# A mixture-of-experts layer in fp32: up biases by a one-hot matmul, Silu read from PSUM, y evicted by ScalarE, b_down added by dense gates

## The diff under test

The up biases no longer pass through DMA and broadcast for each group. All 32 rows of `b_glu` and of `b_lin` plus one are loaded in `dispatch` and kept as hi and lo halves on 64 partitions; a 64-row one-hot stationary (`pick`, written by GpSimd for each group) adds them to PSUM by one matmul at the start of each unit and block. ScalarE takes glu out of PSUM by `Silu` with scale 1.702 (the value is then 1.702 times the wanted one, and the clip becomes a minimum on the result); VectorE clips lin straight from PSUM and does one more operation for hidden. ScalarE takes y out with scale 1/1.702. For a small second block VectorE still joins the two halves. `b_down` is left out of `experts` and added once for each tile in `combine`, as a matmul of the dense gates (32 for each token) with the 32 rows of `b_down`. On TensorE the second block's code comes first, behind branches on its kind, and the first block's code follows once for all kinds. Both first x pieces are now turned together at half 8 and both second ones at half 10.

```diff
+        bias_raw, gated = sb("bias_raw", [2 * E, 2, DFF]), sb("gated_hot", [P, T, TOP_K, E])
+        expert_mod, expert_row = sb("expert_mod", [2 * E, 1]), sb("expert_row", [2 * E, GROUPS])
...
+                for c in (0, 1):
+                    for half in (0, 1):
+                        sp.dma_start(bias_raw[half * E:(half + 1) * E, c], up_biases[c]).then_inc(bias_loaded, 16)
...
+                pool.wait_ge(bias_hi, 2)
+                nc.gpsimd.tensor_tensor(up_bias[E:2 * E], bias_raw[E:2 * E], up_bias[E:2 * E].bitcast(F32), ALU.subtract).then_inc(pool_step, 1)
+                pool.wait_ge(pool_step, 3)
+                pool.wait_ge(gates_ready, 1)
+                nc.gpsimd.tensor_tensor(gated[:], hot[:].rearrange("p k t e -> p t k e"), gate[:].unsqueeze(3).to_broadcast([P, T, TOP_K, E]), ALU.mult).then_inc(pool_step, 1)
+                pool.wait_ge(pool_step, 4)
+                nc.gpsimd.tensor_tensor(gated[:, :, 0:2], gated[:, :, 0:2], gated[:, :, 2:4], ALU.add).then_inc(pool_step, 1)
+                pool.wait_ge(pool_step, 5)
+                nc.gpsimd.tensor_tensor(dense_gate[:], gated[:, :, 0], gated[:, :, 1], ALU.add).then_inc(pool_step, 1)
...
+                nc.gpsimd.tensor_scalar(group_hot[:], expert_row[:], expert_mod[:], None, ALU.is_equal).then_inc(pool_step, 1)
...
+                act.wait_ge(bias_loaded, 64)
+                nc.scalar.activation(bias_raw[:, 1], bias_raw[:, 1], ACT.Copy, bias=1.0).then_inc(lin_shifted, 1)
+                act.wait_ge(lin_shifted, 1)
+                for c in (0, 1):
+                    nc.scalar.activation(up_bias[:, c], bias_raw[:, c], ACT.Copy).then_inc(bias_hi, 1)
...
+                v.tensor_scalar(expert_column[:], columns[:, 0:1].to_broadcast([P, 2 * E]), float(E - 1), None, ALU.min).then_inc(column_spread, 1)
...
+                nc.tensor.matmul(ps_e[0:2 * E, 0:P], expert_column[:], ident[:], start=True, stop=True).then_inc(groups_turned, 1)
...
+    SWISH_MAX = ALPHA * LIMIT / (1.0 + math.exp(-ALPHA * LIMIT))
...
+                def pick_expert(s):
+
+                    nc.gpsimd.tensor_copy(pick[:], group_hot[:, bass.ds(s, 1)].to_broadcast([2 * EXPERTS, P])).then_inc(picked, 1)
+                    nc.gpsimd.tensor_copy(pick_small[:, 0:SMALL], group_hot[:, bass.ds(s, 1)].to_broadcast([2 * EXPERTS, SMALL])).then_inc(picked, 1)
+
                 def store(s):
 
                     second = second_at(pool, s)
+                    pool.wait_ge(y_stored, 32 * (s + 1))
...
-                def spread_up(s):
-
-                    pool.wait_ge(up_bias_loaded, 32 * (s + 1))
-                    pool.sem_inc(pool_waited, 1)
-                    nc.gpsimd.partition_broadcast(bias_g[:], bias_g[0:1, :]).then_inc(up_spread, 1)
-                    nc.gpsimd.partition_broadcast(bias_l[:], bias_l[0:1, :]).then_inc(up_spread, 1)
-
-                def spread_down(s):
-                    pool.wait_ge(down_bias_loaded, 16 * (s + 1))
-                    pool.sem_inc(pool_waited, 1)
-                    nc.gpsimd.partition_broadcast(bias_d[:], bias_d[0:1, :]).then_inc(down_spread, 1)
...
-                def sigmoid(s, c, nb, turns):
-                    act.wait_ge(clipped, 2 * s + c + 1)
-                    if turns or c:
-                        act.wait_ge(swished, 2 * s + c)
-                    nc.scalar.activation(sig[:, 0:nb], glu[:, 0:nb, c * 512:c * 512 + 512], ACT.Sigmoid, scale=ALPHA).then_inc(sig_done, 1)
...
+                def take_glu(s, c, bank, nb, small, done, first):
+
+                    cols = slice(c * 512, c * 512 + 512)
+                    act.wait_ge(half_done, done)
+                    if not first:
+                        act.wait_ge(hid_done, 2 * s - 1 + c)
+                    if small:
+                        nc.scalar.activation(swish[:, 0, cols], ps_u[bank][:, 0], ACT.Silu, scale=ALPHA)
+                        act.wait_ge(glu_joined, 2 * s + c + 1)
+                        nc.scalar.activation(swish[0:SMALL, 1, cols], swish[0:SMALL, 1, cols], ACT.Silu, scale=ALPHA).then_inc(swished, 1)
+                    else:
+                        nc.scalar.activation(swish[:, 0:nb, cols], ps_u[bank][:, 0:nb], ACT.Silu, scale=ALPHA).then_inc(swished, 1)
+
+                def take_down(s, c, bank, nb, small, done):
+
+                    act.wait_ge(y_stored, 32 * (s + 1))
+                    act.wait_ge(half_done, done)
+                    blocks = slice(0, 1 if small else nb)
+                    nc.scalar.activation(y[:, blocks, c * 512:c * 512 + 512], ps_u[bank][:, blocks], ACT.Copy, scale=1.0 / ALPHA).then_inc(y_act, 1)
...
-                def take(to, c, bias, bank, nb, small, sem, before, cols=None):
-
-                    columns = slice(c * 512, c * 512 + 512)
-                    cols = columns if cols is None else cols
+                def take_glu(s, c, bank, small, done, first):
+
                     if small:
-                        v.tensor_tensor(to[0:SMALL, 1, cols], ps_u[bank][0:SMALL, 1], bias[0:SMALL, columns], ALU.add).then_inc(sem, 1)
-                        v.tensor_tensor(to[:, 0, cols], ps_u[bank][:, 0], bias[:, columns], ALU.add)
-                        dve.wait_ge(sem, before + 1)
-                        v.tensor_tensor(to[0:SMALL, 1, cols], ps_u[bank][SMALL:2 * SMALL, 1], to[0:SMALL, 1, cols], ALU.add).then_inc(sem, 1)
+                        part = swish[0:SMALL, 1, c * 512:c * 512 + 512]
+                        dve.wait_ge(half_done, done)
+                        if not first:
+                            dve.wait_ge(hid_done, 2 * s - 1 + c)
+                        v.tensor_copy(part, ps_u[bank][0:SMALL, 1]).then_inc(glu_part, 1)
+                        dve.wait_ge(glu_part, 2 * s + c + 1)
+                        v.tensor_tensor(part, ps_u[bank][SMALL:2 * SMALL, 1], part, ALU.add).then_inc(glu_joined, 1)
                     else:
-                        v.tensor_tensor(to[:, 0:nb, cols], ps_u[bank][:, 0:nb], bias[:, columns].unsqueeze(1).to_broadcast([P, nb, 512]), ALU.add).then_inc(sem, 2)
-
-                def take_glu(s, c, bank, nb, small, done, units):
-
-                    g = glu[:, 0:nb, c * 512:c * 512 + 512]
+                        dve.sem_inc(glu_part, 1)
+                        dve.sem_inc(glu_joined, 1)
+
+                def take_lin(s, c, bank, nb, small, done, first):
+
                     dve.wait_ge(half_done, done)
-                    if not isinstance(s, int):
-                        dve.wait_ge(hid_done, 2 * s)
-                    dve.wait_ge(up_spread, 2 * (s + 1))
-                    take(glu, c, bias_g, bank, nb, small, unit_taken, 2 * units)
-                    dve.wait_ge(unit_taken, 2 * (units + 1))
-                    v.tensor_scalar(g, g, LIMIT, None, ALU.min).then_inc(clipped, 1)
-
-                def swish(s, c, nb):
-                    g = glu[:, 0:nb, c * 512:c * 512 + 512]
-                    dve.wait_ge(sig_done, 2 * s + c + 1)
-                    v.tensor_tensor(g, g, sig[:, 0:nb], ALU.mult).then_inc(swished, 1)
-
-                def take_lin(s, c, bank, nb, small, done, units):
-
-                    dve.wait_ge(half_done, done)
-                    if not isinstance(s, int) or c:
+                    if not first or c:
                         dve.wait_ge(hid_done, 2 * s + c)
-                    take(lin, c, bias_l, bank, nb, small, unit_taken, 2 * units, cols=slice(0, 512))
-                    dve.wait_ge(unit_taken, 2 * (units + 1))
-                    v.tensor_scalar(lin[:, 0:nb], lin[:, 0:nb], LIMIT, -LIMIT, ALU.min, ALU.max).then_inc(lin_clipped, 1)
-                    dve.wait_ge(lin_clipped, 2 * s + c + 1)
+                    if small:
+                        part = lin[0:SMALL, 1]
+                        v.tensor_copy(part, ps_u[bank][0:SMALL, 1]).then_inc(lin_joined, 1)
+                        v.tensor_scalar(lin[:, 0], ps_u[bank][:, 0], 1.0 - LIMIT, 1.0 + LIMIT, ALU.max, ALU.min).then_inc(lin_taken, 1)
+                        dve.wait_ge(lin_joined, 4 * s + 2 * c + 1)
+                        v.tensor_tensor(part, ps_u[bank][SMALL:2 * SMALL, 1], part, ALU.add).then_inc(lin_joined, 1)
+                        dve.wait_ge(lin_joined, 4 * s + 2 * c + 2)
+                        v.tensor_scalar(part, part, 1.0 - LIMIT, 1.0 + LIMIT, ALU.max, ALU.min).then_inc(lin_taken, 1)
+                    else:
+                        dve.sem_inc(lin_joined, 2)
+                        v.tensor_scalar(lin[:, 0:nb], ps_u[bank][:, 0:nb], 1.0 - LIMIT, 1.0 + LIMIT, ALU.max, ALU.min).then_inc(lin_taken, 2)
+                    dve.wait_ge(lin_taken, 4 * s + 2 * c + 2)
                     dve.wait_ge(swished, 2 * s + c + 1)
-                    v.scalar_tensor_tensor(out=hid[:, 0:nb, c * 512:c * 512 + 512], in0=lin[:, 0:nb], scalar=1.0,
-                                           in1=glu[:, 0:nb, c * 512:c * 512 + 512], op0=ALU.add, op1=ALU.mult).then_inc(hid_done, 1)
-
-                def take_down(s, c, bank, nb, small, done):
-
```

(145 more changed lines are left out.)

151 lines of the change are left out of this document (75 added, 76 removed).

## The program it belongs to

```python
logits = (h @ w_router + b_router)                  # h: (1024, 1024), 32 experts
top_val, top_idx = lax.top_k(logits, 4)
gate = softmax(top_val)
# the 4096 (token, expert) pairs are sorted by expert and packed into blocks of 128 rows
def expert_block(xblk, e):
    glu = minimum(xblk @ w_glu[e] + b_glu[e], 7.0)
    lin = clip(xblk @ w_lin[e] + b_lin[e], -7.0, 7.0)
    hid = glu * sigmoid(1.702 * glu) * (lin + 1.0)
    return hid @ w_down[e] + b_down[e]              # all matrices 1024 x 1024, fp32
out = rmsnorm(h + sum over the token's 4 pairs of gate * y, final_g)
```

## The kernel as it stood

| what | value |
|---|---|
| time, median of 3 runs | 2299.52 us |
| lowest and highest run | 2288.21 and 2304.75 us |
| the profiled execution's own time | 2252.43 us |
| its span in the trace | 2250.7 us |
| mean granted TensorE clock, share of full | 0.938 |
| PE busy | 1980.0 us (88%) |
| PEld (weight loads) busy | 1628.5 us (72%) |
| DVE (VectorE) busy | 1704.7 us (76%) |
| ACT (ScalarE) busy | 1041.3 us (46%) |
| POOL (GpSimd) busy | 593.2 us (26%) |
| bytes moved by DMA | 510.67 MB, mean 227 GB/s |

### Its profile

How to read it: one execution, slowest core, us unless ns; L and a number is a source line. 1 busy time by engine, 2 the same in 40 slices (tenths; PEclk the granted TensorE clock), 3 DMA queues, 4 the chain that set the end, 5 groups by cost and what they waited for, 6 DMA issues and landing times. The chain is left out here.

```text
span 2250.7 us, 33817 instructions
## 1 busy us (share of the span) xinstructions
PE 1980.0 (88%) x9760; PEld 1628.5 (72%) x9761; DVE 1704.7 (76%) x1759; ACT 1041.3 (46%) x1038; POOL 593.2 (26%) x383
## 2 busy tenths in 40 slices
PE   5999778799489999889999899989999999999940
PEld 4898657687367877668777678867887788778730
DVE  4111247663569999999999888999898898988837
ACT  4111225432145566655565555664465555554401
POOL 0000003100423234343433522343142232432200
PEclk9999877899589999999999999999999999999965
DMA  4110002032478889997988977997699787987447
GB/s 145 47 45 19 1 3 76 29 113 104 144 251 286 294 308 331 341 345 262 336 286 322 348 265 229 342 339 274 241 323 318 249 288 281 320 278 245 156 192 303
DMA packets 249756, 510.67 MB, mean 227 GB/s; under 512 B 22771, under 2 KB 31491, under 8 KB 247653
## 3 DMA queue, kind: packets, MB, share of 16 engines
q1 hardware_dynamic: 233712, 456.40, 58.9%
q0 software_dynamic: 14640, 48.93, 5.4%
q10 hardware_dynamic: 1348, 4.60, 0.5%
HBM read 473.10 MB, written 36.78 MB: 227 GB/s over the span
## 5 line engine op out<-in xcount | busy, mean ns | idle before, releaser
L1437 DVE TENSOR_TENSOR w_lo<-w_raw,w_hi 128x2048 fp32r<-128x2048 f32 x384 | 895.1, 2343 | 108.2 <-ACT w_hi L1338 74.1
L1338 ACT ACTIVATE w_hi<-w_raw 128x2048 fp32r<-128x2048 f32 x384 | 728.4, 1912 | 369.5 <-PE unit_ps L1593 203.9
L1595 PE MATMUL unit_ps<-w_hi,xT_hi 128*128 128x512 f32 x1024 | 416.3, 407 | 44.3 <-DVE xT_hi L1453 22.1
L1597 PE MATMUL unit_ps<-w_hi,xT_lo 128*128 128x512 f32 x1024 | 405.0, 396 | 0.0
L1596 PE MATMUL unit_ps<-w_lo,xT_hi 128*128 128x512 f32 x1024 | 404.5, 395 | 0.0
L1294 POOL PARTITION_BROADCAST glu_bias<-glu_bias x33 | 91.0, 2758 | 809.0 <-DMA lin_bias<-in_b_lin 802.8
L1595 PEld LDWEIGHTS unit_ps<-w_hi,xT_hi 128*128 128x128 f32 x1024 | 195.3, 191 | 98.1 <-issue 60.8
L1597 PEld LDWEIGHTS unit_ps<-w_hi,xT_lo 128*128 128x128 f32 x1024 | 195.3, 191 | 42.5
L1596 PEld LDWEIGHTS unit_ps<-w_lo,xT_hi 128*128 128x128 f32 x1024 | 196.0, 191 | 37.5
L1595 PE MATMUL unit_ps<-w_hi,hidT_hi 128*128 128x512 f32 x512 | 209.2, 409 | 13.1 <-DVE w_lo L1437 11.6
L1597 PE MATMUL unit_ps<-w_hi,hidT_lo 128*128 128x512 f32 x512 | 201.3, 393 | 0.0
(11 more groups left out here) (291 smaller groups left out, 3329.5 us busy)
## 6 DMA issues: line engine op xcount, KB each, us to landing
w_raw<-in_w_glu SPq DMA_DIRECT2D x128, 1024.0 KB, 5.3
w_raw<-in_w_lin SPq DMA_DIRECT2D x128, 1024.0 KB, 5.2
w_raw<-in_w_down SPq DMA_DIRECT2D x128, 1024.0 KB, 6.7
y_again<-y_rows SPq DMA_DIRECT2D x16, 1024.0 KB, 15.7
w_in_raw<-in_w_in SPq DMA_DIRECT2D x12, 512.0 KB, 4.6
va<-in_x SPq DMA_DIRECT2D x8, 512.0 KB, 4.5
w_out_raw<-in_w_out SPq DMA_DIRECT2D x8, 512.0 KB, 3.4
x_again<-in_x SPq DMA_DIRECT2D x8, 512.0 KB, 5.1
```

The costliest lines, as they stand in the source:

```text
L1338: nc.scalar.activation(wh[:, n % SLOTS], raw[:, raw_slot(n, first)], ACT.Copy).then_inc(w_hi, 1)
L1437: v.tensor_tensor(wl[:, n % SLOTS], raw[:, raw_slot(n, first)], wh[:, n % SLOTS].bitcast(F32), ALU.subtract).then_inc(w_lo, 1)
L1595: nc.tensor.matmul(out, stat_hi[:, j, k, :], wh[:, slot, kk, :], start=(k == 0), stop=False)
L1597: last = nc.tensor.matmul(out, stat_lo[:, j, k, :], wh[:, slot, kk, :], start=False, stop=(k == KT - 1))
```

## A guess before measuring

The prediction took TensorE and VectorE to share the loop's limit, with transfers close behind in one-block groups. Small-group bias matmuls +26 us, one-block gain -45 and edges +8 gave -11 us: 2288 us, range 2252 to 2320.

## On the chip

New time over old: 1.0105, so slower.

The change makes the kernel about 1% slower: 2316.47 us median after (20 runs, 2290.24 to 2337.17) against 2292.59 us before (20 runs), a ratio of 1.0105 with a 95% interval of 1.0057 to 1.0152. The forecast was 2288 us, a little faster. The ratios in this document compare only the faster runs of each kernel, those within 1.5% of its fastest, so they are not the quotients of the medians, which are over all runs.

The account below looks back on a forecast made before the run.

Parts of the forecast that it names:

- a bias matmul at 0.23 us: Expert loop, TensorE: 184 added 512-column matmuls at 0.23 us between starts, 42 us, of which 26 us on the path in small groups.
- The gain in the loop: One-block groups: VectorE stops binding, transfers follow close behind; 37.5 us for 40, less 2.5 x 18 = 45 us.
- the groups with a small block would gain nothing: Expert loop, 14 small groups: TensorE is the limit there, so a lighter VectorE gives nothing.
- the idle time shown: Expert loop, profile before the change: TensorE idle for only 57 us over 1400 us.
- VectorE as the limit of the loop: Expert loop: TensorE and VectorE share the limit; in a 40 us one-block turn VectorE is busy 38.53 us, TensorE 36.19.
- The edges: Dispatch: bias loads, ScalarE copies, longer GpSimd list, 3 us; combine: eight PSUM adds and start of gate transposes, 5 us.
- The sum: Whole kernel: 26 - 45 + 8 = -11 us, giving 2288 us.
- strongest risk: One-block groups stay near 39 us, held by transfers: 18 us back against 34 added; with delayed weight splits, 2320 us.

## Review

### Why the prediction was wrong

The forecast was 2288 us, 0.5% below the 2299.52 us known then; the kernel became 1.05% slower (interval 0.57% to 1.52%). The number lay within the range given, but the direction was wrong. The count of added matmuls was right, their price was not.

**The failing step: a bias matmul at 0.23 us.** The forecast took 184 matmuls at the usual step between starts of 512-column matmuls, 42 us in all: 26 us for the 112 in groups with a small second block, added to the sum, and 17 us inside the turns that it gave the one-block groups. They cost 112.6 us: the changed loop took 1570.6 us, and 1458.0 with only these left out. That is 0.61 us each, so 69 us in place of 26 in the groups with a small block; these 43 us alone are more than the distance from the forecast 11 us faster to the 24 us slower that came. The one-hot stationary has 64 rows (32 experts, hi and lo) and stands alone among 128-row matmuls, so each of them makes TensorE change form twice. With the same matmuls padded by zeros to 128 rows the loop took 1499.5 us and the kernel 2240.94 us, a ratio of 0.9864 to the kernel before (0.9784 to 0.9943) in place of 1.0105. That padding alone turns the sign, so the change of form, 71 us, is the main cause of the measured outcome. Doubling each 64-row matmul added 45.8 us, 0.25 us each: a 64-row matmul is not slow, going to it and back is (0.38 us for both ways). The Trainium skill, in TensorEngine Tiling (Array Packing), section Key Properties, says that a change of tiling mode drains TensorE. The runs agree that the change itself costs, 0.38 us for the way there and back. The forecast had not asked whether the new matmul had the form of its neighbours.

**The gain in the loop: a net number near the mark, by luck.** The forecast gave 45 us: 2.5 us in each of 18 one-block groups, from 40 to 37.5 us with their bias matmuls in, because transfers, seen at 339 GB/s with the DMA engines busy for a share of 0.96, were to hold them at about 38. Without bias matmuls the loop fell from 1542.8 to 1458.0 us, 84.8 us, and ran 90 us on end at 390 GB/s with TensorE full. The rate seen before was what a VectorE-bound loop asked for. A turn of the loop takes the glu and lin units of one group and the down units of the group before; from the starts of TensorE's matmuls in the traces, its mean length was:

| turns with | before, us | changed | padded to 128 rows | without bias matmuls |
|---|---|---|---|---|
| one-block groups alone (9 turns) | 40.9 | 37.4 | 35.8 | 34.9 |
| groups with a small block alone (4 turns) | 59.2 | 62.4 | 59.3 | 57.5 |

The 37.4 us met the 37.5 of the forecast by chance: it is TensorE's own 34.9 and four bias matmuls at 0.61, and no transfer holds it. That the groups with a small block would gain nothing was nearly right (1.7 us a turn). Nor did the idle time shown, 57 us in 1400, bound the gain: a matmul is drawn 0.39 us long at 0.23 us steps, so the last one before each wait hides 0.16 us of it. Between the kernel before and the one without bias matmuls, TensorE's busy time in the loop, for the same 6688 matmuls, fell by 26 us too, from 1472.05 to 1445.91.

**VectorE as the limit of the loop: right in part.** With 192 us of additions that nothing needs given back to VectorE, the loop without bias matmuls took 1502.3 us: 44 of the 85 us. A further wait of ScalarE for VectorE ahead of two weight copies in each turn brought 3.9 us more. Sharing the first block's TensorE code in the kernel before did nothing (ratio 1.0013, 0.9949 to 1.0077; loop 1544.3 us).

Of the remaining 37 us the traces place some 25 at one spot, though no run tries it alone. In the kernel before TensorE waited nine times, 22.1 us in all, for VectorE's last piece of x of a small second block; with the additions put back it did so once, for 1.8 us. The change makes that piece one half of a unit sooner. Six of the nine waits were followed by seven or eight matmuls at the lower of TensorE's two clock levels (1.2 GHz), as here:

```profile
1276.99 0.39 PE L1597 MATMUL unit_ps<-w_hi,hidT_lo 128*128 128x512 f32 x1
1280.25 0.66 PE L1595 MATMUL unit_ps<-w_hi,xT_hi 128*128 128x512 f32 x1 [2.88 <-DVE xT_hi L1453]
1280.71 0.63 PE L1596 MATMUL unit_ps<-w_lo,xT_hi 128*128 128x512 f32 x1
1281.14 0.63 PE L1597 MATMUL unit_ps<-w_hi,xT_lo 128*128 128x512 f32 x1
```

The step there is 0.43 us in place of 0.23, and the granted clock from 1276 to 1291 us is 0.89. That makes 46 slow matmuls against 22 in the loop with the additions and ScalarE's wait put back, an estimated 5 us beside the 20 of the waits. The rest is not settled. VectorE's busy time was put back 38 us short (1347.55 us against 1385.64), in part because one of its 384 weight operations took 2343 ns on average in the kernel before and 2291 in the changed one; and the shorter chain from glu to hidden, the sooner free PSUM banks and the absent broadcasts were not tried apart.

**The edges: the right sign, too small.** The forecast gave 3 us to the dispatch and 5 to the combine; they took 4.4 and 8.7. In the combine VectorE's chain sets the pace, not the transfers. Two neighbouring operations there, after the change:

```profile
2306.41 1.21 DVE L1758 TENSOR_TENSOR h_again<-h_again,bias_ps 128x1024 f32<-128x1024 f32 x1
2307.66 5.32 DVE L1765 SCALAR_TENSOR_TENSOR h_again<-y_again,gate,h_again 128x1024 f32<-128x1024 f32 x4
```

The new addition of 1.21 us stands in a chain that, after the first tile, waits for ScalarE's root and for no transfer, so each of the seven steps from one tile to the next grew from 8.25 to 9.50 us, 8.75 in all. In the dispatch, ScalarE's exponential now stands behind its copies of the bias rows:

```profile
598.47 0.19 DVE L1062 TENSOR_REDUCE gate_total<-gate_shifted 128x8 f32<-128x32 f32 x1 [3.37 <-ACT gate_shifted L1027]
598.69 0.20 DVE L1063 RECIPROCAL gate_total<-gate_total 128x8 f32<-128x8 f32 x1
598.93 2.59 DVE L1064 TENSOR_TENSOR gate<-gate_shifted,gate_total 128x32 f32<-128x32 f32 x1
596.98 4.49 POOL L999 TENSOR_TENSOR up_bias<-bias_raw,up_bias 32x2048 fp32r<-32x2048 f32 x1 [4.42 <-ACT up_bias L1025]
```

The last of VectorE's operations in the kernel before:

```profile
567.77 0.19 DVE L1033 TENSOR_TENSOR gate<-gate_shifted,gate_total 128x32 f32<-128x32 f32 x1
```

VectorE waited 3.37 us for ScalarE and then took 2.59 us over an operation that took 0.19 us before. It ended at 601.52 us, and GpSimd's subtraction of 32x2048 at 601.47. Of the two delays 1.7 us had been a wait for TensorE before.

**The sum, put right.** Bias matmuls 112.6, waits given back -84.8, dispatch 4.4, combine 8.7: +41 us, against +24 us between the medians and at most 35 by the interval. The 17 us between the two are not explained. With the padded form the same sum is -30 us, and the ratio of 0.9864 gives -31, though the medians of all runs lie 49 us apart. The side that the forecast had named as its strongest risk, transfers holding the one-block groups at 39 us, did not happen; that its time, 2320 us, lay near the measured one was chance.

### What to carry to other kernels

Before a small matmul is put among large ones, ask whether it has their form. One lone 64-row matmul among 128-row ones cost 0.61 us here against 0.23 us in the same form, so rows of zeros were worth 71 us of the loop, 3% of the kernel. Where the form must change, matmuls of one form are best kept side by side: a second 64-row one right behind the first cost 0.25 us. A transfer rate seen while another engine was the limit is no ceiling, and a gain on one engine should be priced against what the next engine in line can really do.

### What was not expected of the hardware

- Going from 128-row to 64-row matmuls and back cost 0.38 us each time at full granted clock (1.00, the level of 2.4 GHz), spread over the three steps between starts around it: 0.31, 0.43 and 0.34 us in place of 0.23. The profile's busy time for TensorE stays at 100% across it; the idle time of the weight loads shows it (0.35 and 0.24 us).
- A VectorE operation of 128x32 with two inputs from SBUF took 2.59 us in place of 0.19 while GpSimd ran a 32x2048 subtraction, and ended 0.05 us after it; the two VectorE operations just before it, with one input each, took 0.19 and 0.20 us beside the same subtraction, as in the kernel before. The Trainium skill, in GPSIMD Engine Reference, section Specifications, lists GpSimd's SBUF interfaces as shared with VectorE where that has two SBUF inputs; these rows agree, and no run here tests it.
- Weight transfers held 390 GB/s for 90 us beside full TensorE work, where the kernel before showed 339 GB/s in a one-block turn.
